# A fused two-block network on one core: sums of squares on GpSimd, modulation sums taken later, and a reordered last norm

### Which function is being tuned?

```python
def rmsnorm(x, g):
    x32 = x.astype(jnp.float32)
    y = x32 * lax.rsqrt(jnp.mean(x32 * x32, axis=-1, keepdims=True) + RMS_EPS)
    return y.astype(x.dtype) * g
...
    mod = c_act @ w_ada[l] + b_ada[l]
    sh1, sc1, g1, sh2, sc2, g2 = jnp.split(mod, N_ADA, axis=-1)
    u = modulate_2(rmsnorm_2(h, norm_mix_g[l]), sh1, sc1)
...
    y = y.reshape(Bsz, S, D_SSD) * jax.nn.silu(z)
    y = rmsnorm_2(y.reshape(Bsz, S, SSD_GROUPS, D_SSD // SSD_GROUPS), norm_g.reshape(SSD_GROUPS, -1))
...
    h = h + g1[:, None, :] * mixed
    u2 = modulate_2(rmsnorm_2(h, norm_ffn_g[l]), sh2, sc2)
    h = h + g2[:, None, :] * moe_ffn(...)
return rmsnorm_2(h, final_norm_g)
```

### What does the change do?

For five means GpSimd adds the squares of chunks 1 to 5 onto chunk 0 in place, and TensorE multiplies only chunks 0, 6 and 7, all behind the stage; for `fin` both sets are treated so. In the first half of a stage behind a norm (`project_first`) the modulation matmuls of the first tile come behind the second tile. In the stage `xp` ScalarE does two silus together and the squares of `ysq` one step later. At the end, each bank of the experts' sums is marked done by itself, and the last norm multiplies by gain and root in one VectorE instruction for chunks 0 to 5, while ScalarE multiplies chunks 6 and 7 by the gain and GpSimd by the root.

```diff
@@ -515,6 +515,7 @@
                 load_down(b, chosen[0])
                 load_down(b + 1, chosen[1])
             for k in range(0, KD, 2):
+                w.wait_ge(*at("na2", "out", k))
                 w.wait_ge(*at("na2", "out", k + 1))
                 e.dma_start(out[k * P:(k + 2) * P, :].rearrange("(k p) t -> p k t", p=P), nsq[:, k:k + 2, :]).then_inc(
                     *mark("s_out", ("out", k), by=16))
@@ -536,6 +537,18 @@
                 if n < 4:
                     w.wait_ge(*at("csq", 2 * n))
                 e.tensor_tensor(csq[:, 0:n, :], csq[:, 0:n, :], csq[:, n:2 * n, :], ALU.add).then_inc(*mark("s_pool", ("csq", n)))
+            def sum_squares(tag):
+                for k in range(1, 6):
+                    w.wait_ge(*at("sq", tag, k))
+                    w.wait_ge(*at("sq", tag, 0) if k == 1 else at("sum", tag, k - 1))
+                    e.tensor_tensor(nsq[:, 0, :], nsq[:, 0, :], nsq[:, k, :], ALU.add).then_inc(*mark("s_pool", ("sum", tag, k)))
+                    if tag == "fin":
+                        w.wait_ge(*at("sqg", k))
+                        w.wait_ge(*at("sqg", 0) if k == 1 else at("sumg", k - 1))
+                        e.tensor_tensor(gsq[:, 0, :], gsq[:, 0, :], gsq[:, k, :], ALU.add).then_inc(*mark("s_pool", ("sumg", k)))
+
+            for tag in ("n2a", "n1b", "n2b", "fin"):
+                sum_squares(tag)
             w.wait_ge(*at("csT"))
             e.dma_start(cs_rows, csT).then_inc(*mark("s_rows", ("cs rows",), by=16))
             w.wait_ge(*at("cs rows"))
@@ -569,6 +582,7 @@
                 w.wait_ge(*at("rest", n))
                 e.tensor_tensor(pooled[:, n, :], dst[:, 16:272], pp[i][:, 16:272], ALU.subtract).then_inc(
                     *mark("s_pool", ("pooled", n)))
+            sum_squares("n2c")
 
             w.wait_ge(*at("free", "e_in", 0))
             w.wait_ge(*at("free", "e_in", 1))
@@ -582,6 +596,11 @@
             w.wait_ge(*at("hi", m))
             e.tensor_tensor(w_split(m)[1], w_raw(m), w_split(m)[0].bitcast(F32), ALU.subtract).then_inc(*mark("s_pool", ("lo", m)))
 
+            for k in (6, 7):
+                w.wait_ge(*at("x g", k))
+                w.wait_ge(*at("nr", "out"))
+                e.tensor_tensor(nsq[:, k, :], xT[:, k, :], nr[:, :], ALU.mult).then_inc(*mark("s_pool", ("na2", "out", k)))
+
 
 
         def tensor(e):
@@ -620,12 +639,14 @@
                     *mark("s_matmul", ("full", "ms", tag)))
 
             def mean_part(tag, k):
+
                 if k == 0:
                     hold(w, 7, "ms", tag)
+                    w.wait_ge(*at("sum", tag, 5))
                 w.wait_ge(*at("sq", tag, k))
                 ins = e.matmul(banks[7][:, 0:T], ones_d[:, :], nsq[:, k, :], start=k == 0, stop=k == KD - 1, skip_group_check=True)
                 if tag == "fin":
-                    w.wait_ge(*at("sqg", k))
+                    w.wait_ge(*at("sumg", 5) if k == 0 else at("sqg", k))
                     ins = e.matmul(banks[7][:, T:2 * T], ones_d[:, :], gsq[:, k, :], start=False, stop=k == KD - 1,
                                    skip_group_check=True)
                 if k == KD - 1:
@@ -649,14 +670,13 @@
                     for n in range(4):
                         ins = one(ts[n // 2 * 2], n, k)
                 ins.then_inc(*mark("s_matmul", ("used", ts[0]), ("used", ts[2])))
-                hooks(("w", ts[0]))
                 for k in range(4, KD):
                     for n in range(2):
                         ins = one(ts[1], n, k)
                         if k == KD - 1:
                             ins.then_inc(*mark("s_matmul", ("full", name, n), *[("used", ts[1])] if n else []))
-                hooks(("w", ts[1]))
-                hooks(("w", ts[2]))
+                for m in ts[0:3]:
+                    hooks(("w", m))
                 for n in range(2, 4):
                     for k in range(4, KD):
                         ins = one(ts[3], n, k)
@@ -667,9 +687,6 @@
                 per = -(-nk // 4)
                 ts = STAGE[name]
                 for blk in range(a, len(ts) // per if b is None else b):
-                    if mean and blk >= 2:
-                        mean_part(mean, 2 * blk - 4)
-                        mean_part(mean, 2 * blk - 3)
                     o = [take(w, name, 2 * blk + j)[:, 0:T] for j in range(2)]
                     for i in range(per):
                         m = ts[blk * per + i]
@@ -688,9 +705,9 @@
                                 ins.then_inc(*mark("s_matmul", *keys))
                         hooks(("w", m))
                 if mean:
-                    for k in range(4, KD):
-                        if k == 6:
-                            warm(1)
+                    mean_part(mean, 0)
+                    warm(1)
+                    for k in (6, 7):
                         mean_part(mean, k)
 
 
@@ -1095,7 +1112,10 @@
                     for part in range(2):
                         ins = e.matmul(acc[n], y[p % 2][part][:, n * P:(n + 1) * P], selT[p % 2], start=False,
                                        stop=p == NPAIR - 1 and part == 1, skip_group_check=True)
-                ins.then_inc(*mark("s_matmul", ("scattered", p)))
+                    if p == NPAIR - 1 and n % 2:
+                        ins.then_inc(*mark("s_matmul", ("acc done", n // 2), *[("scattered", p)] if n == KD - 1 else []))
+                if p < NPAIR - 1:
+                    ins.then_inc(*mark("s_matmul", ("scattered", p)))
 
             for k in range(KD):
                 gather(0, k)
@@ -1446,11 +1466,13 @@
                     hi_to(STAGE["xp"][2 * q + i] + AHEAD)
                     if q and i == 0:
                         xp_out(q - 1)
+                if 1 <= q < 3:
+                    for n in range(8 * q - 8, 8 * q, 4):
+                        w.wait_ge(*at("yz", n // 4))
+                        act(ysq[:, n:n + 4, :], yf[:, n:n + 4, :], ACT.Square, ("ysq", n // 4))
                 if q < 2:
                     for n in range(8 * q, 8 * q + 8, 4):
                         act(zs[:, n:n + 4, :], zs[:, n:n + 4, :], ACT.Silu, ("zs", n // 4))
-                        w.wait_ge(*at("yz", n // 4))
-                        act(ysq[:, n:n + 4, :], yf[:, n:n + 4, :], ACT.Square, ("ysq", n // 4))
                 if q >= 2:
                     gated_roots(4 * q - 8)
             hi_to(STAGE["gt"][0] + AHEAD)
@@ -1521,6 +1543,8 @@
                 w.wait_ge(*at("acc out", n))
                 act(nsq[:, n, :], xT[:, n, :], ACT.Square, ("sq", "out", n))
             root("out", nr[:, :])
+            for k in (6, 7):
+                act(xT[:, k, :], xT[:, k, :], ACT.Copy, ("x g", k), scale=sm("final_g2", k, k + 1))
 
 
 
@@ -2262,11 +2286,12 @@
                     c = slice(n * 512, (n + 1) * 512)
                     stt(y[p % 2][1][:, c], bank("down", p, n)[:, :], wslot[p % 2], y[p % 2][0][:, c].bitcast(F32), ALU.mult,
                         ALU.subtract, ("y", p, n), ("free", "down", p, n))
-            w.wait_ge(*at("scattered", NPAIR - 1))
             for n in range(KD):
+                w.wait_ge(*at("acc done", n // 2))
                 stt(xT[:, n, :], acc[n], g2c[:, n:n + 1], xT[:, n, :], ALU.mult, ALU.add, ("free", "acc out", n), ("acc out", n))
             root("out")
-            norm_apply("out", xT, sm("final_g2"), None, None, nr[:, :])
+            for k in (0, 1, 2, 3, 4, 5):
+                stt(nsq[:, k, :], xT[:, k, :], sm("final_g2", k, k + 1), nr[:, :], ALU.mult, ALU.mult, ("na2", "out", k))
 
         block = ctx.enter_context(nc.Block())
         block.tensor(tensor)
```

### What did one profiled run look like?

How to read it: one execution, slowest core, us unless ns; L and a number is a source line. 1 busy time by engine, 2 the same in 40 slices (tenths; PEclk the granted TensorE clock), 3 DMA queues, 4 the chain that set the end, 5 groups by cost and what they waited for, 6 DMA issues and landing times.

```text
span 1960.2 us, 30599 instructions
## 1 busy us (share of the span) xinstructions
PE 1899.5 (97%) x12705; PEld 1429.9 (73%) x12705; DVE 1085.2 (55%) x2181; ACT 744.9 (38%) x1233; POOL 61.5 (3%) x83
## 2 busy tenths in 40 slices
PE   7999999999999999999999999999999999999997
PEld 3796579999898999899889998444454454444443
DVE  4755687877797887599876666222222222212213
ACT  3324644443434444465564443222222222222212
POOL 1000000000000000000134001000000000000000
PEclk9999999999999999999999999999999999999999
DMA  8546447877675877446444554878778787878782
GB/s 317 185 151 205 161 151 249 265 254 264 216 239 191 280 266 257 156 162 216 144 148 151 177 183 162 319 287 341 312 309 341 278 335 297 359 295 354 296 321 81
DMA packets 89802, 474.15 MB, mean 242 GB/s; under 512 B 10032, under 2 KB 11184, under 8 KB 70976
## 3 DMA queue, kind: packets, MB, share of 16 engines
q1 hardware_dynamic: 87776, 464.95, 65.3%
q0 software_dynamic: 1312, 4.23, 0.8%
q10 hardware_dynamic: 576, 3.02, 0.4%
HBM read 546.58 MB, written 1.08 MB: 279 GB/s over the span
## 4 chain that ended last, share of the span: by engine, by line
PE 86%; DVE 8%; ACT 2%; POOL 1%; DMA 1%; issue 1%; POOLq 0%; SPq 0%; DVEq 0%; ACTq 0%
PE bank L1064 17%; PE bank L592 14%; PE bank L593 13%; PE bank L594 13%; PE bank L1087 9%; PE bank L1096 5%; PE bank L1051 5%; DVE wlo L1538 2%; DVE arena L1551 2%; PE bank L779 1%; ACT whi L1135 1%; PE bank L626 1%; PE bank L804 1%; DVE nsq L1551 1%; DMA raw<-in_early_tiles 1%
## 5 line engine op out<-in xcount | busy, mean ns | idle before, releaser
L592 PE MATMUL bank<-low,whi 128*128 128x256 f32 (+1 forms) x1728 | 505.8, 293 | 10.6 <-DVE wlo L1538 4.8
L594 PE MATMUL bank<-low,wlo 128*128 128x256 f32 (+1 forms) x1728 | 499.6, 289 | 0.0
L1538 DVE TENSOR_TENSOR wlo<-raw,whi 128x1024 fp32r<-128x1024 f32 x308 | 371.5, 1217 | 171.1 <-ACT whi L1135 170.7
L593 PE MATMUL bank<-low,whi 128*128 128x256 f32 x1600 | 456.9, 286 | 0.0
L1135 ACT ACTIVATE whi<-raw 128x1024 fp32r<-128x1024 f32 x310 | 320.0, 1043 | 216.2 <-PE bank L594 214.2
L592 PEld LDWEIGHTS bank<-low,whi 128*128 128x128 f32 x1728 | 335.6, 194 | 18.3 <-ACT work L1139 6.1
L594 PEld LDWEIGHTS bank<-low,wlo 128*128 128x128 f32 x1728 | 335.5, 194 | 2.5
L593 PEld LDWEIGHTS bank<-low,whi 128*128 128x128 f32 x1600 | 311.3, 195 | 0.1
L1139 ACT ACTIVATE work<-bank 128x256 f32<-128x256 f32 (+1 forms) x215 | 84.8, 399 | 474.1 <-PE bank L1064 297.2
L593 PE MATMUL bank<-top,whi 128*128 128x256 f32 (+1 forms) x736 | 215.0, 292 | 0.0
L1542 DVE TENSOR_TENSOR work<-bank,work 128x256 f32<-128x256 f32 (+1 forms) x93 | 37.2, 419 | 278.2 <-ACT work L1139 278.2
(11 more groups left out here) (303 smaller groups left out, 2751.2 us busy)
## 6 DMA issues: line engine op xcount, KB each, us to landing
raw<-in_tiles SPq DMA_DIRECT2D x302, 512.0 KB, 4.2
arena<-in_exp_in SPq DMA_DIRECT2D x48, 2048.0 KB
raw<-in_raw_tiles SPq DMA_DIRECT2D x98, 512.0 KB, 4.5
arena<-in_exp_down SPq DMA_DIRECT2D x48, 1024.0 KB
raw<-in_exp_in SPq DMA_DIRECT2D x24, 2048.0 KB, 7.9
split_f<-in_exp_in SPq DMA_DIRECT2D x24, 2048.0 KB
raw<-in_exp_down SPq DMA_DIRECT2D x24, 1024.0 KB, 7.6
nsq<-in_exp_down SPq DMA_DIRECT2D x24, 1024.0 KB
```

Source lines behind the costliest of these rows:

```text
L592: e.matmul(o, ah, bh, start=first, stop=False)
L593: e.matmul(o, ah, bl, start=False, stop=False)
L594: return e.matmul(o, al, bh, start=False, stop=last)
L1538: e.tensor_tensor(lo, w_raw(n), hi.bitcast(F32), ALU.subtract).then_inc(*mark("s_wlo", ("lo", n)))
```

### What were the times without the change?

| what | value |
|---|---|
| time, median of 3 runs (range) | 1961.88 us (1958.25 to 1962.28) |
| profiled execution: time, span | 1961.99 us, 1960.2 us |
| PE busy | 1899.5 us (97%) |
| DVE, ACT, POOL busy | 1085.2 us (55%), 744.9 us (38%), 61.5 us (3%) |
| PE in the chain that ended last | 86% |
| feed-forward of layer 1, 620 to 824 us: PE, DVE busy | 202.22, 150.11 us of 204 |
| attention output stage, 270 to 292 us: PE, DVE busy | 20.93, 19.38 us of 22 |
| POOL add of two 128x256 tiles | 724 to 776 ns |
| POOL idle in pooling before its window sums, for a ScalarE copy | 9.8 us |
| ACT idle in 980 to 1060 us before the squares of `ysq`, for VectorE | 5.6 us |

### Did it help?

Faster: a run takes 1.1% less time than it did.

The changed kernel takes 1937.91 us (median of 4 runs, 1934.44 to 1940.46) beside 1960.48 us for the kernel before (median of 4, 1958.25 to 1962.28, with one execution more than the 3 of the table above), so it is 22.6 us shorter. The ratio is 0.989, with a 95% interval of 0.9876 to 0.9903.

A forecast was written before the change was run, and what follows sets the result against it. TensorE, busy 97% of the span, was taken to bound the kernel nearly everywhere. Gains of 11 + 6 + 3 + 1.1 + 2.2 = 23 us, less 1 us for new waits, gave 1940 us, range 1930 to 1953 us.

The forecast's parts named there:

- TensorE bounds nearly everything, and 30 matmuls of 0.43 us less are about 11 us.: In the five means, removing 30 matmuls from TensorE's stream takes off 12.9 us, about 11 us without the attention output stage.
- only become waiting: Attention output stage, VectorE busy 19.38 of 22 us: four removed matmuls there, 1.7 us, probably turn into waiting without gain.
- GpSimd's sum is in time.: At the means, GpSimd's last sum, some 0.75 us an add, has most of a weight matmul block as slack; no delay.
- Three waits of 2.5 us for modulation sums nearly vanish, 6 us.: At the first tiles behind a norm, three TensorE waits nearly vanish when placed 24 matmuls later; 6 us counted.
- The 4.3 us wait for a ScalarE copy, 3 us.: Pooling stage: the copy waits for GpSimd's windows; ScalarE hands over the first chunk earlier, 3 us counted.
- The end: 1.1 us from the scatter, 2.2 us from the last norm.: Kernel end: first chunks added before the last scatter ends, 1.1 us; last norm's multiplications 4.8 to 2.6 us, 2.2 us.
- The way to a slower kernel: At five means, GpSimd's 32 operations disturb VectorE and sums come late, 5 us each: about 1965 us; slower chance 0.03.

### Why was the prediction right, and which of its terms were off?

Forecast were 1940 us, in 1930 to 1953 us; measured were 1937.91 us. The cause of the outcome is not one part but three of about equal size. Each was run alone on the kernel before: the sums on GpSimd made it 6.5 us shorter (3.7 to 9.2), the later modulation matmuls 7.1 us (4.7 to 9.6), the silus with the new end 7.6 us (4.9 to 10.4). That is 21.2 us, and all together measured 22.6 us (19.0 to 24.3 by the interval of the ratio), so no effect of the parts on one another is seen, within the 5 us or so to which the sum of the parts is known.

**TensorE bounds nearly everything, and 30 matmuls of 0.43 us less are about 11 us.** The mechanism held, the size was too large: 6.5 us. The matmuls do take 0.43 us each, 10.7 us in the four later stretches, and there about 8.4 us came off, an estimate from traces with equally long stretches at the lower clock (1.7, 1.3, 3.8 and 1.6 us). The rest was not traced to one cause; part of it came back as TensorE's waits for squares, which grew from 0.2 to 1.4 us in these stretches. The step that failed is that the removed matmuls of the attention output stage "only become waiting" and cost nothing else. That stage went from 25.3 to 27.0 us. VectorE sets its pace, and each of the five GpSimd additions held up one VectorE operation by 0.5 us. Additions of constants that nobody reads, in the kernel before and with all its matmuls, five of them in this stage, made it 26.8 us; the changed kernel with that one mean back on TensorE made it 25.1 us. The prediction priced an addition at 0.75 us on GpSimd and at nothing on VectorE, where multiply-adds of 0.48 us took 0.96 us beside one and scalings of 0.35 us took 0.86 us. The Trainium skill, "SBUF — State Buffer", section "Who interferes with whom", has the rule: VectorE and GpSimd share one pair of ports, and a VectorE instruction with two inputs in SBUF contends with a GpSimd instruction that reads SBUF. By that rule the trace agrees for the multiply-adds: they have two inputs in SBUF, and the additions read SBUF.

**GpSimd's sum is in time.** Right: in the whole changed kernel TensorE waited 0.4 us once for a sum.

**Three waits of 2.5 us for modulation sums nearly vanish, 6 us.** The total was near (7.1 us), but by two errors that cancel. First, the waits in the two feed-forwards did vanish and gave more than their length: counted from the first weight matmul of the stage to its next sum, 5.4 us for a wait of 2.6 us, and 4.1 us for one of 2.5 us. The prediction took a wait at its length. In the profiled execution of the kernel before, each is followed by a stretch at a granted clock of 0.50, in which matmuls follow each other every 0.21 us instead of 0.12 us. That does not happen every time. In all traces together such a fall came behind five of the seven waits of this length in the feed-forwards and cost 1.5 to 3.0 us; behind the other two there was none, and in the six places where the wait was taken out there was none either. So a wait there was worth 2.6 to 5.6 us, 4 us on average. Three filler matmuls, whose results nobody reads, laid over each wait kept the clock at 1.00 in both feed-forwards, which fits standing still as the cause but is one trace, and the second feed-forward kept it twice without fillers; the filled kernel as a whole was not faster (ratio 1.0001, 0.999 to 1.0012), so how much the clock alone is worth in the total stays open. Second, in the convolution stage the wait did not vanish. Two sums are due there in a row; moved behind the second tile, the first was ready, the second was waited for 4.2 us, and the slow stretch came behind that. This place lost 1.8 us, where the prediction counted its wait as a gain. It could have been read from the code: that stage has two halves of a modulation product at its second tile, the others one.

**The 4.3 us wait for a ScalarE copy, 3 us.** Right in mechanism, a little small: the wait is gone, and with the silus and the end alone that stretch was 4.4 us shorter.

**The end: 1.1 us from the scatter, 2.2 us from the last norm.** The first is right: 6.0 us became 4.7 us from the start of the last scatter to the root. The second is too large: from the root to the end of the span 9.5 us became 8.5 us. The step that failed is that GpSimd's two multiplications run beside VectorE's six at no cost; the two VectorE multiplications beside them took 0.95 us each, the other four 0.47 us, so the six took 3.40 us instead of 2.6 us. The multiplications before lasted until 1957.70 us, 5.1 us and not 4.8 us, as the row at 1957.43 has another 0.26 us. That makes 1.7 us gained in them, of which the end of the span shows about 1 us; the stores of the output follow them, and what they took back was not tested.

**The way to a slower kernel** was GpSimd disturbing VectorE and late sums, 5 us at each mean. The disturbance is real, but 0.5 us an addition, and it reached the end only in the one stage where VectorE sets the pace; there it cost 1.7 us.

### What carries over to other kernels?

Work moved to GpSimd is not free for VectorE: price each GpSimd operation that reads SBUF as a hold-up of the VectorE operation beside it (0.5 us for a 128x256 addition here), and move it only into stages where VectorE has room. A wait of TensorE costs more than its length if the granted clock falls behind it, so look at the clock behind a wait before pricing its removal, and in more than one execution: the same wait of 2.5 us cost 2.6 us in two traces and 4.1 us in two others. When a wait is to be moved behind other work, look at what the next item in the same queue waits for: a second sum due at the same place turned 2.5 us into 4.2 us.

### What did the runs show of the hardware?

Behind waits of TensorE of 2.5 to 2.6 us at the start of a feed-forward the granted clock fell to 0.50, the 1.2 GHz level, in five of seven cases, for 3.4 or 6.8 us, and matmuls then followed each other every 0.21 us instead of 0.12 us. In two cases it stayed at 1.00, and so it did in the two feed-forwards where three filler matmuls were laid over the wait and in the six places where there was no wait. In the convolution stage the fillers did not hold it: it fell behind the later wait of 1.31 us. The Trainium skill, "TensorE: Matmul & The Clock Gate", section "What's actually happening", states that the clock is gated by how busy TensorE has been of late, and the trace agrees: the falls to 0.50 at the start of the feed-forwards came behind waits, and never where the wait was gone.

A VectorE operation beside a GpSimd addition or multiplication of 128x256 took 0.47 to 0.51 us longer, and the GpSimd operation itself 0.74 to 1.00 us. Twelve such pairs were seen: five in the attention output stage of the changed kernel, five in that of the kernel with the additions that nobody reads, and two in the last norm.

The part of the program ahead of the change, with the same code in all kernels, took between 257.0 and 262.3 us from one profiled execution to the next, and the experts' stretch 760.9 to 764.1 us. A difference of some 2 us is therefore read between near landmarks, not from the span. The time of one kernel goes with its mean granted clock: of the 31 executions of the kernel before, the three at 0.986 took 1960.55 to 1962.56 us and the two at 0.993 took 1955.05 and 1955.25 us.
